# Hybrid attention and expert kernel: the first gather of the expert stage in two parts, by block of tokens

**Trace summary.** How to read it: one execution, slowest core, us unless ns; L and a number is a source line. 1 busy time by engine, 2 the same in 40 slices (tenths; PEclk the granted TensorE clock), 3 DMA queues, 4 the chain that set the end, 5 groups by cost and what they waited for, 6 DMA issues and landing times.

```text
span 1183.2 us, 13684 instructions
## 1 busy us (share of the span) xinstructions
PE 1089.6 (92%) x5153; PEld 523.4 (44%) x5153; DVE 333.2 (28%) x777; ACT 248.5 (21%) x479; POOL 73.5 (6%) x126
## 2 busy tenths in 40 slices
PE   6899998989999989898989898989898989898988
PEld 5778887554343424242434343424243434343433
DVE  4668766133121303030303030212121212121212
ACT  4686764101010101010101010101010101010101
POOL 4623501000000000000000000000000000000000
PEclk8999999989999999999999999999999999999999
DMA  9744533959999999999999999999999999999995
GB/s 328 244 137 160 178 129 131 412 207 389 426 427 427 429 428 427 429 429 428 429 428 428 429 429 427 430 428 429 429 427 429 429 428 429 429 428 429 428 428 213
DMA packets 48182, 442.21 MB, mean 374 GB/s; under 512 B 5340, under 2 KB 6536, under 8 KB 22968
## 3 DMA queue, kind: packets, MB, share of 16 engines
q1 hardware_dynamic: 46688, 437.37, 88.7%
q0 software_dynamic: 1392, 4.38, 1.3%
q10 hardware_dynamic: 72, 0.06, 0.0%
HBM read 440.69 MB, written 1.10 MB: 373 GB/s over the span
## 4 chain that ended last, share of the span: by engine, by line
PE 60%; DMA 33%; DVE 2%; issue 2%; ACT 2%; POOL 1%; SPq 1%; POOLq 0%; ACTq 0%
PE bank L1368 34%; PE bank L1149 22%; DMA ring<-in_expert_w_gate_up 17%; DMA slot<-in_expert_w_gate_up 15%; PE bank L1154 1%; PE bank L1397 1%; POOL ss L550 1%; POOL rs L551 1%; SPq L417 1%; ACT ring_r L602 0%; DMA g_rows<-in_attn_norm_g 0%; DMA bt<-bias_line 0%; ACT e L685 0%; PE bank L1405 0%; DVE e L904 0%
## 5 line engine op out<-in xcount | busy, mean ns | idle before, releaser
L1368 PE MATMUL bank<-ring,r_k 128*64 128x512 f32 x2304 | 522.5, 606 | 51.7 <-DMA ring<-in_expert_w_gate_up 48.6
L1368 PEld LDWEIGHTS bank<-ring,r_k 128*64 128x64 f32 x2304 | 174.6, 139 | 373.1 <-issue 371.2
L1368 PE MATMUL bank<-slot,r_k 128*64 128x512 f32 x768 | 171.8, 595 | 16.5 <-DMA slot<-in_expert_w_gate_up 12.9
L1097 DVE TENSOR_TENSOR xres<-xres,bank 128x512 f32<-128x512 f32 x68 | 46.8, 688 | 396.2 <-PE bank L1149 396.2
L1368 PEld LDWEIGHTS bank<-slot,r_k 128*64 128x64 f32 x768 | 60.3, 137 | 121.2 <-issue 121.2
L1103 DVE TENSOR_SCALAR slot<-bank 128x256 f32<-128x256 f32 x64 | 27.2, 425 | 298.4 <-PE bank L1368 298.4
L1149 PE MATMUL bank<-ring_r,xres_r 128*128 128x512 f32 (+1 forms) x416 | 103.8, 391 | 3.4 <-ACT ring_r L602 3.4
L784 ACT ACTIVATE pT<-bank 128x256 f32<-128x256 f32 x16 | 6.1, 384 | 416.3 <-PE bank L1426 416.3
L1149 PEld LDWEIGHTS bank<-ring_r,xres_r 128*128 128x128 f32 x416 | 75.2, 191 | 18.5 <-issue 4.5
L1149 PEld LDWEIGHTS bank<-pT,yb 128*128 128x128 f32 x544 | 68.4, 201 | 14.0 <-issue 13.0
L1149 PE MATMUL bank<-pT,yb 128*128 128x128 f32 x544 | 72.8, 289 | 1.0 <-DVE pT L1057 1.0
(11 more groups left out here) (167 smaller groups left out, 634.4 us busy)
## 6 DMA issues: line engine op xcount, KB each, us to landing
ring<-in_expert_w_gate_up SPq DMA_DIRECT2D x96, 2048.0 KB, 26.8
ring<-in_expert_w_down SPq DMA_DIRECT2D x46, 2048.0 KB, 26.9
slot<-in_expert_w_gate_up SPq DMA_DIRECT2D x30, 2048.0 KB, 26.9
slot<-in_expert_w_down SPq DMA_DIRECT2D x16, 2048.0 KB, 26.9
ring<-in_w_in SPq DMA_DIRECT2D x11, 2048.0 KB, 9.2
bt<-bias_line POOLq DMA_DIRECT2D x16, 256.0 KB, 3.8
ring<-in_w_out SPq DMA_DIRECT2D x2, 2048.0 KB, 8.5
slot<-in_expert_w_gate_up SPq DMA_DIRECT2D x4, 1024.0 KB, 15.6
```

The lines of the kernel that those rows point to most:

```text
L1097: nc.vector.tensor_tensor(xs, xs, Z[t][:, :], ALU.add).then_inc(scat_read, 1)
L1368: last = nc.tensor.matmul(ps[half, :], lhsT[:, k, half], chunk_row(c + a, r, c0), start=start, stop=stop)
```

**Timings so far.**

- measured time: 1184.95 us (1184.82 to 1185.43)
- profiled execution: 1185.08 us, span 1183.2 us
- PE busy: 1089.6 us, 92% of the span
- DVE, ACT, POOL busy: 28%, 21%, 6%
- moved by DMA: 442.21 MB, mean 374 GB/s
- TensorE clock granted, mean: 0.984 of full

**Computes.**

```python
x = x + einsum('bsd,de->bse', mix, w_out)                       # output projection
t = rms_norm(x, ffn_norm_g)
logits = t @ router_w + router_b                                # 32 experts
top_vals, top_idx = lax.top_k(logits, 4)
combine = sum(one_hot(top_idx) * softmax(top_vals)[..., None], axis=1)
for e in range(32):
    gu = t @ w_gate_up[e] + b_gate_up[e]                        # 1024 x 2048
    gate, up = minimum(gu[:, ::2], 7), clip(gu[:, 1::2], -7, 7)
    act = (up + 1) * gate * sigmoid(gate * 1.702)
    out += combine[:, e:e+1] * (act @ w_down[e] + b_down[e])    # 1024 x 1024
x = x + out
```

**Change tried.** The first gather's sum is split by token block. Block 0's products are put before and after `router(1, 1)`, ahead of block 1's mask; block 1's come once block 1's one-hots are ready. Each bank is first started by one product of ones with zeros over 512 columns, and the gather's products accumulate. Block 0's positions come from its own mask by one small product inside the last output product, and the one-hots are made per block (`positions(t)`). The transposes and the router's products of block 0 get other places inside the last two output products, `router(1, 0)` goes ahead of the transposes of (1, 1), and two sets of banks are renamed. The loads and all jobs are untouched.

```diff
@@ -260,7 +260,8 @@
         O = bank[7]
         TR = [bank[3:5], bank[5:7]]
         OUT = [[bank[0], bank[2]], [bank[1], bank[0]]]
-        LG = [bank[7], bank[1]]
+        LG = [bank[7], bank[2]]
+        XT = [bank[3:5], [bank[5], bank[3]]]
         POS = bank[1]
         GU = bank[6:8] + bank[0:2]
         Y = bank[2:4]
@@ -302,6 +303,7 @@
             sem(n) for n in ("route_mm", "logit_ready", "wexp_ready", "mask_ready", "pos_mm",
                              "comb_ready", "jobs_ready"))
         combT_mm, combT_ready = sem("combT_mm"), sem("combT_ready")
+        oneh_first = sem("oneh_first")
         oneh_ready, onew_ready, gather_mm, xgT_ready, onewT_mm, onewT_ready, sel_ready = (
             sem(n) for n in ("oneh_ready", "onew_ready", "gather_mm", "xgT_ready",
                              "onewT_mm", "onewT_ready", "sel_ready"))
@@ -494,6 +496,7 @@
 
             pool.dma_start(tab[:, :], table[:, :]).then_inc(line_parts_in, 16)
             pool.dma_start(oh, one_hot[:, :]).then_inc(line_parts_in, 16)
+            link(nc.gpsimd.memset(zero[:, :], 0.0))
             nc.gpsimd.memset(nhalf[:, :], -0.5).then_inc(consts, 1)
             nc.gpsimd.memset(ones[:, :], 1.0).then_inc(consts, 1)
             link(nc.gpsimd.memset(ident[:, :], 0.0))
@@ -1006,7 +1009,7 @@
 
                 dve.wait_ge(x1T_mm, TT * b + t + 1)
                 nc.vector.tensor_tensor(x1T[:, 4 * b:4 * b + 4, t * P:(t + 1) * P],
-                                        TR[t][b][:, :].rearrange("p (b s) -> p b s", b=4),
+                                        XT[t][b][:, :].rearrange("p (b s) -> p b s", b=4),
                                         g2[:, 4 * b:4 * b + 4].unsqueeze(2).to_broadcast([P, 4, P]),
                                         ALU.mult).then_inc(x1T_ready, 1)
 
@@ -1042,14 +1045,22 @@
             x1_norm(0)
             dve.wait_ge(consts, 7)
             top_experts(0)
+
+            def positions(t):
+
+                dve.wait_ge(pos_mm, t + 1)
+                link(nc.vector.scalar_tensor_tensor(key[:, t, 0:NE], POS[:, t * NE:(t + 1) * NE], 1.0, mask[:, t, :],
+                                                    ALU.add, ALU.mult))
+                k2 = key[:, t, 0:2].unsqueeze(2).to_broadcast([P, 2, SLOTS])
+                io = iota_s[:, :].unsqueeze(1).to_broadcast([P, 2, SLOTS])
+                return nc.vector.tensor_tensor(oneh[:, t, :].rearrange("p (a s) -> p a s", a=2), io, k2, ALU.is_equal)
+
             x1_sum(1, 1)
+            positions(0).then_inc(oneh_first, 1)
             x1_gain(1, 1)
             top_experts(1)
             x1_norm(1)
-
-            dve.wait_ge(pos_mm, 1)
-            link(nc.vector.scalar_tensor_tensor(key[:, :, 0:NE], POS[:, 0:TT * NE].rearrange("p (t e) -> p t e", t=TT), 1.0,
-                                                mask[:, :, :], ALU.add, ALU.mult))
+            positions(1).then_inc(oneh_ready, 1)
 
             def one_hot_of(job):
                 k2 = key[:, :, bass.ds(2 * job, 2)].unsqueeze(3).to_broadcast([P, TT, 2, SLOTS])
@@ -1061,7 +1072,6 @@
                 return nc.vector.tensor_tensor(sel[:, :], sel_base[:, :],
                                                sel_pair[:, bass.ds(pair, 1)].to_broadcast([96, 2 * SLOTS]), ALU.is_equal)
 
-            one_hot_of(0).then_inc(oneh_ready, 1)
             select(0).then_inc(sel_ready, 1)
             for turn in range(1, TURNS):
                 last = nc.vector.tensor_scalar(key[:, :, turn * NE:(turn + 1) * NE], key[:, :, 0:NE],
@@ -1271,7 +1281,7 @@
                     mix_transposes(0)
                     mix_transposes(1)
 
-            def out_product(t, d, between=None):
+            def out_product(t, d, between):
 
                 ps, c = OUT[t][d][:, :], N_IN + d
                 cols = slice(t * P, (t + 1) * P)
@@ -1284,18 +1294,17 @@
                     pe.wait_ge(mixT_ready, MIX_GROUPS * t + g + 1)
                     for kk in MIX_BLOCKS[g]:
                         last = mm(ps, mixT[:, kk, cols], ring[:, dense_buf(c), kk, :], kk == 0, kk == KB - 1)
-                        if kk == 2 and between is not None:
-                            between()
-                    if g == 1 and (t, d) == (1, 1):
-                        router(0, 0)
-                        router(0, 1).then_inc(route_mm, 1)
+                        if kk in between:
+                            between[kk]()
                 last.then_inc(out_mm, 1)
 
             def x1_transpose(t, b):
                 pe.wait_ge(x1_ready, TT * b + t + 1)
                 pe.wait_ge(mixT_ready, MIX_GROUPS * t + MIX_GROUPS)
+                if (t, b) == (1, 1):
+                    pe.wait_ge(x1T_ready, 1)
                 for kk in range(4 * b, 4 * b + 4):
-                    last = nc.tensor.transpose(TR[t][b][:, (kk % 4) * P:(kk % 4 + 1) * P], xres[:, t, block_cols(kk)], ident[:, :])
+                    last = nc.tensor.transpose(XT[t][b][:, (kk % 4) * P:(kk % 4 + 1) * P], xres[:, t, block_cols(kk)], ident[:, :])
                 last.then_inc(x1T_mm, 1)
 
             def router(t, b):
@@ -1305,24 +1314,46 @@
                 return last
 
             mix_transposes(MIX_GROUPS - 1)
-            out_product(0, 0)
+            out_product(0, 0, {})
             for g in range(MIX_GROUPS):
                 mix_transposes(MIX_GROUPS + g)
-            out_product(1, 0)
-            out_product(0, 1, lambda: x1_transpose(0, 0))
-            x1_transpose(1, 0)
-            out_product(1, 1, lambda: x1_transpose(0, 1))
+            out_product(1, 0, {})
+            out_product(0, 1, {2: lambda: x1_transpose(0, 0), 5: lambda: x1_transpose(1, 0)})
+
+            def first_router():
+
+                router(0, 1).then_inc(route_mm, 1)
+
+            def first_positions():
+
+                pe.wait_ge(consts, 4)
+                pe.wait_ge(mask_ready, 1)
+                mm(POS[:, 0:NE], tri[:, :], mask[:, 0, :]).then_inc(pos_mm, 1)
+
+            out_product(1, 1, {0: lambda: x1_transpose(0, 1), 2: lambda: router(0, 0), 3: first_router, 6: first_positions})
+
+            def gather_first(b, t):
+
+                pe.wait_ge(h2_ready, t + 1)
+                pe.wait_ge(oneh_ready if t else oneh_first, 1)
+                if t == 0:
+                    mm(XG[b][:, :], ones[:, :], zero[:, :].bitcast(BF)[:, 0:1].to_broadcast([P, CH]), True, False)
+                for kk in range(4 * b, 4 * b + 4):
+                    last = mm(XG[b][:, (kk % 4) * P:(kk % 4 + 1) * P], h2[:, t, block_cols(kk)], oneh[:, t, :], False, t == 1 and kk == 4 * b + 3)
+                return last
+
+            router(1, 0)
             x1_transpose(1, 1)
-            router(1, 0)
+            gather_first(0, 0)
             router(1, 1).then_inc(route_mm, 1)
-
-            pe.wait_ge(consts, 4)
+            gather_first(1, 0)
             pe.wait_ge(mask_ready, TT)
-            mm(POS[:, 0:NE], tri[:, :], mask[:, 0, :])
             mm(POS[:, NE:2 * NE], ones[:, :], mask[:, 0, :], True, False)
             mm(POS[:, NE:2 * NE], tri[:, :], mask[:, 1, :], False, True)
             mm(POS[:, 2 * NE:3 * NE], ones[:, :], mask[:, 0, :], True, False)
             mm(POS[:, 2 * NE:3 * NE], ones[:, :], mask[:, 1, :], False, True).then_inc(pos_mm, 1)
+            for b in range(2):
+                gather_first(b, 1).then_inc(gather_mm, 1)
 
             def gather_half(b):
                 for kk in range(4 * b, 4 * b + 4):
@@ -1331,10 +1362,6 @@
                                   t == 0, t == TT - 1)
                 last.then_inc(gather_mm, 1)
 
-            pe.wait_ge(h2_ready, TT)
-            pe.wait_ge(oneh_ready, 1)
-            gather_half(0)
-            gather_half(1)
             pe.wait_ge(comb_ready, TT)
             for t in range(TT):
                 last = nc.tensor.transpose(QT[0:NE, (2 + t) * P:(3 + t) * P], comb[:, t, 0, :], ident[:, :])
```

**Predicted.** A PE and DVE chain up to job 0 was taken as the bound, with DMA run dry; 2.83 - 0.6 + 0.2 = 2.4 us at mean pace, set to 2.1 for the clock, gave 1182.8 us, range 1181.9 to 1184.3.

**Effect.** New time over old: 0.9978, so close to no change.

Over 12 runs of each the changed kernel took 1183.62 us (1181.20 to 1185.90) and the kernel before 1185.45 us (1184.82 to 1188.92). The ratio is 0.9978, with a 95% interval of 0.9971 to 0.9986: a small gain, beyond its uncertainty. Measured again later, in another batch, the changed kernel took 1184.03 us (11 runs) against 1185.71 (22 runs), ratio 0.9984 (0.9975 to 0.9993). The profiled execution took 1184.13 us, with a span of 1182.4 us. PE's busy time hardly moved, 1091.0 us after 1089.6.

The account below looks back on a forecast made before the run.

Parts of the forecast that it names:

- The main cause: Gather ahead of job 0: half of it, 2.83 us at the mean rate, leaves the chain; 2.1 us gain expected overall.
- A start made earlier reaches the end one for one: From job 0's start on: bringing it forward brings every later load forward, and the end gains the same amount.
- Delay of block 1's router: Last router product of block 1, behind block 0's first gather part: 0.6 us later, an estimate.
- the gather's part: First bank's part ahead of router(1, 1): 1.1 to 1.4 us, mostly hidden behind the last sum, transposes and gain.
- One-hots of one block: Between block 1's router and its gather: making one-hots for one block only wins back 0.2 us.
- the slow case: Block 1's 16 gather instructions all at the low clock: 3.4 us, leaving a gain of 1.8 us.
- the fast one: Block 1's 16 gather instructions at the high clock: 2.3 us, with the copies limiting the gain to 2.5 us.
- The copies behind DVE's work on the combine weights: Copies before job 0, behind DVE's combine work: at the high clock they limit the gain to 2.5 us.

**Why the prediction was right in its size, and where it erred.**

**The main cause.** The kernel became faster because half of the first gather no longer stands between block 1's one-hots and the first expert job: 16 instructions in 3.12 us instead of 32 in 5.66. With everything else of the change kept and only the gather made whole again, the kernel took 1185.64 us, 0.9998 of the kernel before, and the first expert product came 2.38 us later than in the changed kernel (31.28 us after the sum of block 1's first half, against 28.90; that sum lies ahead of all that the change moves, and "after the anchor" below means after it). The prediction named this cause, 1182.8 us and a gain of 2.1 us. Measured were 1183.62 us, inside its range, and a gain of 0.22% (0.14 to 0.29%) by the ratio, which is 2.6 us; the difference of medians is 1.8 us. Measured again, the changed kernel took 1184.03 us and gained 0.16% (0.07 to 0.25%), 1.7 us by the medians. Its two traces have gains of 2.2 and 1.9 us. The forecast counted from 1184.95 us, the median of three runs; over 12 runs the kernel before took 1185.45, which is 0.5 of the 0.8 us by which 1182.8 was too low.

**A start made earlier reaches the end one for one.** This held. The stretch from the first expert product to the end is 926.78 us before and 926.82 after. With 16 spare products (32 instructions whose result nobody reads) put on the chain ahead of block 1's half, the job started 4.20 us later, that stretch was 926.57, and the time rose to 1187.80 us. Over all eight traces of this case it lies between 926.25 and 926.97 us. The reason is that the loads of new weights wait for the first products: the first of them starts 3.62 us after the first expert product in both kernels (260.04 after 256.42 us, and 259.20 after 255.58). DMA is saturated (425 to 428 GB/s) afterwards.

**Delay of block 1's router.** It was predicted at 0.6 us and blamed on the part of block 0's gather placed ahead of the last router product. It measured 0.42 us, and the step failed on the reason. With that part removed the router's result is read 20.68 us after the anchor, with it 20.73: the part costs 0.05 us. The other 0.37 come with the new order. The transposes of block 1's first half now lie inside the third output product, whose sum starts 7.81 us after the anchor and not 7.34 (234.49 and 232.62 us in the two traces), and block 0's transposes, moved up to follow the first block of the last product, wait for that sum (PE's weight load is idle for 0.75 us ahead of them). The last sum starts 0.32 us late; how the 0.32 divides among these steps isn't shown.

**What the new order is for.** The prediction saw that router(1, 0) ahead of the last transposes hides the gather's part, and gave no price for going without. With the gather split and block 0's work in its old order, the router's result is read 21.33 us after the anchor, 1.02 later than in the kernel before (20.31), though the last sum starts as early as there. Compared at full clock, both with five products read by nobody that fill PE's gaps, the split kernel starts its experts at 28.81 us in the old order and at 28.21 in the new one. The order is worth 0.60 us once the gather is split, and nothing with a whole gather (31.28 against 31.14 before).

**One-hots of one block.** 0.2 us was predicted. From the router's result to the gather's start it measured 3.01 us instead of 3.17, so 0.16.

**The clock.** The prediction put block 1's half between 2.3 us at the higher level and 3.4 us at the lower, and took a gain between the 1.8 us of the slow case and the 2.5 of the fast one. It measured 3.12 and 3.51 us in two executions, with a granted clock of 0.50 from about 251 to 254.5 us, so both were near the slow case. With 3.51 us the gain was 1.90 us, with 3.12 it was 2.24. Both exceed 1.8 us because the net delay ahead of the gather was 0.26 us and not 0.4, the second also because 3.12 us is less than the 3.4 of the slow case. That 2.1 us came so near is in part luck, a gather nearer to the slow case than forecast against a smaller delay. In a kernel with PE kept at work in its gaps (0.72 us ahead of the products on block 1's mask, 0.91 ahead of the gather) the clock stayed at 1.00, the job started 0.69 us sooner and the time was 1182.09 us (5 runs). So the lower level costs the changed kernel 0.7 us in one of its traces and 1.0 in the other. The copies behind DVE's work on the combine weights limit the rest, as forecast, though at 2.93 us of gain in that trace (28.21 us after the anchor against 31.14) and not at the 2.5 predicted. That filling the gaps is what kept the clock up isn't shown: both traces with filled gaps had 1.00, but so had one of four with the gaps open.

By the Trainium skill, page "TensorE: Matmul & The Clock Gate", section "Part 1: The HAM clock gate", the granted clock takes only two values, and the same kernel can show different numbers of slow products in different runs, depending on the monitor's phase when the kernel starts. The traces agree: the two executions of the changed kernel had the lower level with 3.12 and 3.51 us for the same 16 instructions, and a kernel with the same two gaps (the split gather with block 0's work in its old order) kept 1.00 throughout and took 2.12 us for them.

**What stays open.** Block 0's work in its old order, with the gather split and nothing to keep PE busy, had a median of 1184.71 us with a range of 6 us, although its profiled execution was the fastest at 1181.96. Its four executions under 1183 us had a mean granted clock of 0.984 to 0.986, its five above 1186 us one of 0.978 to 0.983. That those met the lower clock at a worse place fits this, and the narrower times with the spare products (12 runs, median 1183.02), but no trace of a slow one was taken. The 0.9 us between the two kernels with spare products (1182.09 and 1183.02, from different batches) exceeds the traces' 0.60 by less than either's spread. The 1.5 us between the changed kernel and the same with its gaps filled exceeds the 0.69 us of the traces, and that isn't explained.

**What to carry to other kernels.**

When a sum over blocks waits for the last block's selector, accumulate the other blocks' share while the last selector is computed. What it gives is the share that leaves the chain, here 2.54 us (5.66 less 3.12), less the delay of what is pushed back, here 0.26 us net, and where loads wait for the first products and then saturate DMA it reaches the end in full. Here the four column blocks of a bank are sums that stay open together, and each bank was started by a single product of zeros. By the Trainium skill, page "PSUM — Partial Sum Buffer", section "PSUM: the matmul accumulator", the starting flag of a second sum in a bank makes the first sum's next product overwrite instead of add; no run here tried it without, and the product of zeros has a row of 0.38 us on PE for each bank. For effects of 2 us, compare stretches from an event just ahead of the change: the arrival there differed by up to 1.6 us between executions whose code is the same up to there (225.13 to 226.70 us), with a stay at the lower clock level near 190 us in the late ones.

**What the runs showed of the hardware.**

In the changed kernel the granted clock fell to 0.50 near 251 us, while PE was working again, after gaps of only 0.72 and 0.91 us; in another kernel the same gaps left it at 1.00. The lower level lasted from 245.6 to 252.4 us in the kernel before and from 251.2 to 254.6 in the changed one. An instruction of the gather (128x128, float32) has a median row of 421 ns in the changed kernel's trace, mostly at the lower level, and of 281 ns where the clock stayed at 1.00. Adding 32 such instructions to the chain cost 4.34 us (7.46 against 3.12), less than the 5.66 us that the gather's 32 took in the kernel before, since the stay at the lower level didn't grow with the work.
